# A hybrid decoder block on eight cores: the scan turned back on VectorE, gate 0's weights beside the memory's, head 0 in two parts

## The diff under test

It does seven things.
1. The scan's turn back (`unturn`) moves from GpSimd to VectorE, with the same six operations for each half.
2. Gate 0's weights get a place of their own, across the regions `lam` and `m`, instead of slot 3. SP sends the fill right after the memory's; it waits for the splits, for block 3's low part and for ScalarE's squares of block 3. Since the table of `mtab` and the last turned piece of `lam` lie over it, VectorE waits for gate 0's matmuls ahead of `mtab` 0, and ScalarE ahead of `lturn` 3.
3. Gate 3 loses its `lo` steps and so is projected in f32 by `project_whole` with the unsplit tokens (8 matmuls, each in two records).
4. Head 0: `wq` 0 and `score2` 0 become `wq_first` 0 and 1, `wqh` 0 and 1, `sch` 0 and 1. Each half of the head (128 queries) is projected, copied and scored by itself, and the first half of its contraction runs ahead of the second half of the transposes. VectorE finds the best eight of one half while the other is scored, and its selection stands ahead of `xe`.
5. Head 0's and all heads' first index is written straight into the list (one operation instead of two, and ahead of the others).
6. `out` 1 is cut in two: `out_more` (rows 4 and 5), then the first transposes, then rows 6 and 7.
7. `STEPS` is a new order throughout. Among it: block 5's low part ahead of block 4's rotation on VectorE, the memory's keys `mk` ahead of k 5, v 5 ahead of `mv` and gate 0 right behind it, `g` behind `score` on TensorE, all `mtab` pieces ahead of block 6's rotation.

The diff, with the table of steps cut to a few lines:

```diff
--- before.py
+++ after.py
@@ -103,7 +103,7 @@
-SLOT_OF = {"uq": 0, "k": 1, "v": 2, "mem": 3, ("gate", 0): 3, ("gate", 1): 5, ("gate", 2): 4, ("gate", 3): 3, "q": 5, "g": 0,
+SLOT_OF = {"uq": 0, "k": 1, "v": 2, "mem": 3, ("gate", 0): 6, ("gate", 1): 5, ("gate", 2): 4, ("gate", 3): 3, "q": 5, "g": 0,
@@ -122,46 +122,46 @@
...
-    ("memgain",), ("tokens", 4), ("fill", "mem"), ("k", 3), ("pool", ("rows", 4)), ("x", 7), ("x", 4), ("act", ("v", 3)), ("powers",), ("memdiag",),
...
-    ("gate", 3), ("bu", 1), ("g", 7), ("qkturn", 1), ("qkturn", 0), ("stateout",), ("ascore", 0), ("score",), ("dve", ("g", 7)),
...
+    ("fill", ("gate", 0)), ("u", 2), ("k", 3), ("pool", ("rows", 4)), ("pool", ("k", 4)), ("x", 7), ("x", 4), ("memdiag",), ("lo", "mem", 4, 4),
...
+    ("act", ("gate", 2)), ("gm", 7), ("carry",), ("scan", 0), ("unturn", 0, 0), ("unturn", 0, 1), ("lo", "g", 0, 4), ("v", 7), ("bu", 0),
...
+    ("lo", ("out", 1), 6, 2), ("out_half", 1), ("out", 0), ("out_more",), ("hturn", 0), ("out", 1), ("wq_first", 0), ("hturn", 1), ("sel", 0),
...
@@ -273,7 +273,7 @@
-    wf = {u: at("w", 16384 * SLOT_OF[u], "wf_" + "".join(str(x) for x in (u if isinstance(u, tuple) else (u,))), [P, KD, HALF]) for u in FILL_ORDER}
+    wf = {u: at(*(("w", 16384 * SLOT_OF[u]) if SLOT_OF[u] < NSLOT else ("lam", 6144)), "wf_" + "".join(str(x) for x in (u if isinstance(u, tuple) else (u,))), [P, KD, HALF]) for u in FILL_ORDER}
@@ -552,6 +552,10 @@
                     splits_done(sp)
+                elif unit == ("gate", 0):
+                    splits_done(sp)
+                    x_low(sp, 3)
+                    sp.wait_ge(sq_done, TURN_OF[3] + 1)
                 elif unit == ("gate", 2):
@@ -638,23 +642,6 @@
-            elif k == "unturn":
-                    pool.wait_ge(scanned, ct + 1)
-                        pool.wait_ge(x_ready, ct)
-                    pool.tensor_tensor(t0, wr, c, ALU.mult)
-                    pool.tensor_tensor(wr, t0, t1, ALU.subtract)
-...
@@ -791,6 +778,8 @@
+                if s[1] == 3:
+                    by_pe(act, ("gate", 0))
@@ -898,9 +887,16 @@
-                    by_pe(act, ("score2", s[1] - 2))
+                    by_pe(act, ("score2", s[1] - 2) if s[1] > 2 else ("sch", 1))
+            elif k == "wqh":
+                by_pe(act, s)
+                act.activation(q_t[0][:, s[1], :], bank(s)[:, 0:P], ACT.Copy).then_inc(main_out["act"], 1)
+            elif k == "sch":
+                act.wait_ge(hrs_done, 1)
+                by_pe(act, s)
+                act.activation(s_sb[:, s[1], :], bank(s)[:, 0:P], ACT.Copy, scale=one(H_RS)).then_inc(misc_out["act"], 1)
@@ -1179,10 +1175,14 @@
+            elif k == "out_more":
+                for kd in range(4, 6):
+                    parts_done(pe, ("out", 1), kd)
+                    three(bank(("out", 1)), lambda i: mer_t[:, kd, i, :], lambda i: wparts[("out", 1)][:, kd, :, 1 - i], False, False)
-                for kd in range(KD // 2, KD):
+                for kd in range(4 if s[1] == 0 else 6, KD):
@@ -1202,6 +1202,24 @@
+            elif k == "wq_first":
+                ps = free(("wqh", s[1]))
+                read_out(pe, ("hturn", 0))
+                fill_done(pe, ("wq", 0), 0)
+                for kd in range(KD // 2):
+                    pe.matmul(tile(ps, 0), tile(wf[("wq", 0)][:, kd, :], s[1]), h_t[:, kd, :], start=kd == 0, stop=False)
+            elif k == "wqh":
+                ps = bank(s)
+                read_out(pe, ("hturn", 1))
+                fill_done(pe, ("wq", 0), 1)
+                for kd in range(KD // 2, KD):
+                    mm = pe.matmul(tile(ps, 0), tile(wf[("wq", 0)][:, kd, :], s[1]), h_t[:, kd, :], start=False, stop=kd == KD - 1)
+                mm.then_inc(main_full, 1)
+            elif k == "sch":
+                ps = free(s)
+                read_out(pe, ("wqh", s[1]))
+                pe.wait_ge(keys_in, 16)
+                pe.matmul(tile(ps, 0), q_t[0][:, s[1], :], keys[:, s[1], :], start=True, stop=True).then_inc(misc_full, 1)
@@ -1409,6 +1427,7 @@
+                    by_pe(dve, ("gate", 0))
@@ -1493,6 +1512,23 @@
+            elif k == "unturn":
+                _, ct, half = s
+                c, sn = (etab[:, i, 4 * ct:4 * ct + 4, :].rearrange("p a b -> p (a b)") for i in range(2))
+                wr, wi = ws[:, ct, 0, :], ws[:, ct, 1, :]
+                t0, t1, t2 = (t[:, :] for t in scan_tmp)
+                if half == 0:
+                    dve.wait_ge(scanned, ct + 1)
+                    if ct:
+                        dve.wait_ge(x_ready, ct)
+                    tt(t0, wr, c, ALU.mult)
+                    tt(t1, wi, sn, ALU.mult)
+                    link(tt(t2, wr, sn, ALU.mult))
+                else:
+                    tt(wr, t0, t1, ALU.subtract)
+                    link(tt(wi, wi, c, ALU.mult))
+                    tt(wi, wi, t2, ALU.add).then_inc(x_ready, 1)
@@ -1593,24 +1629,27 @@
-                read_out(dve, ("score2", hd))
+                keys = [s_sb[:, 2 * hd + r, :] for r in range(2)]
+                    read_out(dve, ("score2", hd))
-                keys = [s_sb[:, 2 * hd + r, :] for r in range(2)]
-                first8(keys, top, topi, range(2))
+                    first8(keys, top, topi, range(2))
+                else:
+                    for r in range(2):
+                        read_out(dve, ("sch", r))
+                        first8(keys, top, topi, [r])
+                stt(idx[:, PK * hd:PK * hd + 1], topi[:, 0, 0:1], float(NK), topi[:, 1, 0:1], ALU.mult, ALU.add).then_inc(idx_ready, 1)
-                stt(chosen[:, 0:1], topf[:, 0, 0:1], float(NK), topf[:, 1, 0:1], ALU.mult, ALU.add)
-                dve.tensor_copy(idx[:, PK * hd:PK * hd + 1], chosen[:, 0:1]).then_inc(idx_ready, 1)
```

85 lines of the change are left out of this document (38 added, 47 removed), and 9 rows, old and new, of the table STEPS.

## The computation

```python
n = rms_norm(h, norm_mix)
z = n @ w_in      # q, k, v, g of retention; S5 input u; memory queries; three gates
ret = retention(rope(q), rope(k) * dk**-0.5, v)            # 4 heads of 128, decaying state
ret = rms(ret) * silu(g)
ssm = s5(u, ...)                                           # x = lam * x + B u ; y = Re(C x) + D u
mattn = softmax(q_m @ k_m.T / 8) @ v_m                     # 256 memory tokens
merged = sig(g_R) * (ret @ w_ret) + sig(g_S) * (glu(gelu(ssm)) @ w_s5) + sig(g_M) * (mattn @ w_mem)
h = h + merged @ w_out
xt = rms_norm(h, norm_ffn)
s = (xt @ w_q) . keys                                      # 8 heads, 2 halves, 128 keys each
idx, w = the 16 best of the sums of the two halves' top 16, softmax
h = h + sum over 8*16 of gelu(xt . peer_u[idx]) * w * peer_v[idx]
y = rms_norm(h, norm_final)
```

## The kernel as it stood

| | |
|---|---|
| time before, median of 3 runs | 685.09 us (684.96 to 686.84) |
| the profiled execution | 684.08 us, span of its slowest core (6) 682.3 us |
| spans of the 8 cores | 674.5 to 682.3 us, mean granted TensorE clock 0.887 to 0.904 |
| busy, share of the span | TensorE 78%, weight loads 40%, VectorE 66%, ScalarE 25%, GpSimd 33% |
| moved by DMA | 191.37 MB, of them 134.23 MB by the gathers' queue |
| chain of waits that ended last | DMA 31%, TensorE 29%, VectorE 25%, issue 7%, GpSimd 4%, ScalarE 3% |

### One profiled run, no edit

How to read it: one execution, slowest core, us unless ns; L and a number is a source line. 1 busy time by engine, 2 the same in 40 slices (tenths; PEclk the granted TensorE clock), 3 DMA queues, 4 the chain that set the end, 5 groups by cost and what they waited for, 6 DMA issues and landing times.

```text
span 682.3 us, 6399 instructions; the slowest of 8 cores (674.5 to 682.3 us)
## 1 busy us (share of the span) xinstructions
PE 531.8 (78%) x1998; PEld 275.9 (40%) x2018; DVE 452.5 (66%) x1113; ACT 170.0 (25%) x395; POOL 225.8 (33%) x204
## 2 busy tenths in 40 slices
PE   2999999999977999885975775766786776757765
PEld 0466566455455648852422232322332323223322
DVE  3889915999998577349477477476377386485434
ACT  4676452012032102241112022021021021021112
POOL 0137431200288002332533432332332342433310
PEclk9999989999988799997977876796776787887898
DMA  8996115559977274999999999999999999999993
GB/s 226 324 298 229 62 32 149 221 167 326 340 277 247 101 263 165 277 341 333 338 333 330 339 330 332 333 336 333 333 336 337 333 337 333 333 334 335 333 329 161
DMA packets 31137, 191.37 MB, mean 280 GB/s; under 512 B 3584, under 2 KB 3840, under 8 KB 9984
## 3 DMA queue, kind: packets, MB, share of 16 engines
q0 software_dynamic: 18432, 134.23, 58.3%
q1 hardware_dynamic: 11664, 55.03, 24.1%
q10 hardware_dynamic: 1008, 1.71, 1.1%
HBM read 190.43 MB, written 0.52 MB: 280 GB/s over the span
## 4 chain that ended last, share of the span: by engine, by line
DMA 31%; PE 29%; DVE 25%; issue 7%; POOL 4%; ACT 3%; SPq 0%; POOLq 0%; DVEq 0%; ACTq 0%
DMA rows<-in_experts,idx 25%; PE main L1004 11%; PE main L1202 4%; PE main L944 3%; PE main L943 3%; DVE junk L1656 3%; PE main L945 3%; DMA x_turned<-in_x_turned 2%; DMA wf_gate<-in_units 2%; DMA stage<-in_split_units 1%; DVE match L1642 1%; DVE match L1643 1%; DVE x_split L1292 1%; DVE chosen L1644 1%; PE misc L1138 1%
## 5 line engine op out<-in xcount | busy, mean ns | idle before, releaser
L1004 PE MATMUL main<-rows,diag 128*128 128x512 f32 x508 | 267.3, 690 | 109.9 <-ACT diag L715 109.9
L1656 DVE CUSTOM_DVE_ANT_0 junk<-rows,x_expert 128x1024 f32<-128x1024 f32 x128 | 154.3, 1226 | 128.2 <-DMA rows<-in_experts,idx 127.9
L685 POOL DMA_INDIRECT rows<-in_experts,idx x128 | 139.3, 1089 | 252.2 <-PE main L1004 194.9
L1004 PEld LDWEIGHTS main<-rows,diag 128*128 128x128 f32 x508 | 110.5, 222 | 266.8 <-issue 135.7
L943 PE MATMUL main<-w,x_split 128*128 128x512 bf16 (+1 forms) x183 | 64.9, 354 | 15.9 <-DVE w L1296 12.9
L917 ACT ACTIVATE gel<-hid 128x4 f32<-128x4 f32 (+2 forms) x37 | 7.6, 205 | 250.8 <-DVE hid L1656 250.8
L944 PE MATMUL main<-w,x_split 128*128 128x512 bf16 (+1 forms) x191 | 67.7, 354 | 0.5
L945 PE MATMUL main<-w,x_split 128*128 128x512 bf16 (+1 forms) x191 | 67.7, 354 | 0.1
L715 ACT ACTIVATE diag<-con,fac 128x128 f32<-128x128 f32 x127 | 41.0, 390 | 8.3 <-DVE fac L1258 8.1
L1301 DVE TENSOR_TENSOR wf_gate<-wf_gate 128x2048 bf16<-128x2048 f32 x12 | 32.2, 2699 | 8.2 <-DMA wf_gate<-in_units 8.2
L943 PEld LDWEIGHTS main<-w,x_split 128*128 128x128 bf16 x192 | 19.1, 100 | 32.4 <-issue 13.2
(11 more groups left out here) (364 smaller groups left out, 711.5 us busy)
## 6 DMA issues: line engine op xcount, KB each, us to landing
wf_gate<-in_units SPq DMA_DIRECT2D x12, 1024.0 KB, 11.4
wf_wq<-in_units SPq DMA_DIRECT2D x8, 1024.0 KB, 9.5
...
wf_out<-in_units SPq DMA_DIRECT2D x4, 1024.0 KB, 10.7
...
more_stage<-in_split_units SPq DMA_DIRECT2D x12, 256.0 KB, 10.4
...
```

The costliest lines, as they stand in the source:

```text
L685: pool.indirect_dma_start(buf[n % NBUF][:, :], None, ins["experts"], bass.IndirectOffsetOnAxis(idx[:, n:n + 1], 0)).then_inc(got[n % NBUF] ...
L1004: mm = pe.matmul(sum_ps[j][:, :], diag[:, n % 8, :], buf[n % NBUF][:, D + j * HALF:D + (j + 1) * HALF], start=False, stop=n == SLOTS - 2)
L1656: dve.tensor_tensor_reduce(junk[:, n % 2, :], buf[n % NBUF][:, 0:D], xe[:, :], 1.0, 0.0, ALU.mult, ALU.add, hid[:, n:n + 1]).then_inc(dott ...
```

## Expected

The expert gathers were taken as a stage of fixed length, so their start sets the time. Terms -9.4, -8.4 and -1.8 sum to -19.6, less 1.6 for hand-overs -18.0: 684.08 to 666.1 us, range 660 to 676.

## On the chip

The edit saved 2.6% of the run time.

The changed kernel takes 666.25 us (median of 4 runs, 664.97 to 667.84), the kernel before on the same chip 685.03 (4 runs, 681.98 to 686.84). The ratio is 0.9736, with a 95% interval of 0.971 to 0.9761: 18 us faster; 666.1 was forecast. In some executions the cores of one die run at a lower clock and the time is some per cent longer; those are left out of every time and ratio here. The profiled execution took 666.37 us, its span is 664.6 (682.3 before), and its slowest core is core 3, not core 6.

A forecast was written before the change was run, and what follows sets the result against it.

The forecast's parts named there:

- the shorter wait at block 5: TensorE waits about 1 us instead of 2.95 for block 5's low part and keeps its clock; without this, 4.6 us less gain.
- part 1: Up to the last table: early gate 0 weights and new order make the tables ready at 132.4 instead of 141.8, -9.4 us.
- part 2: From q's second low part to the first merged half: 74.3 us instead of 82.7, -8.4 us.
- rival 4: The fills' queue becomes the bound, parts 2 and 3 shrink to what the earlier start gives: -9.4, 674.7 us; chance 0.03.
- the step on TensorE's clock: Sign for the stretch before the merged half: TensorE's clock at 1.00 around 200 to 215 us.
- gate 3 in f32 is covered: Gate 3 on TensorE takes 7.1 instead of 5.2 us, +1.9, ending at 181; VectorE reads scores only at 189.
- The price of the turn on VectorE: Between the tables and merged half: two turns of six operations, 0.69 us each, add 8.3 us to VectorE.
- Rival 3: The scan's turns cost VectorE half of GpSimd's 28.6 us, 14.3 instead of 8.3: total -12.0, 672.1 us; chance 0.03.
- Part 3: Head 0, from out 1 to the selection and gathers: split projection and scores, x_expert moved behind, -1.8 us.
- The 1.6 us given back for hand-overs: Taken off the summed gain of -19.6 us for small hand-overs between engines that the steps leave out, giving -18.0.
- Rival 5: VectorE waits before mtab for gate 0; each microsecond past 114.2 costs one, at 135 the time is 687 us; chance 0.04.

The follow-up runs named there:

- e2: Changed kernel with gate 0's weights asked for only when the memory's projections are over, still into their own place: 670.39 us, ratio 0.991 to the kernel before.
- e1: Changed kernel with the two turns of the scan on GpSimd again, all orders as changed: 665.15 us, ratio 0.9823 to the kernel before.
- e3: Changed kernel with gate 3 in two bf16 parts again, two low parts more on VectorE: 668.37 us, ratio 0.9799 to the kernel before.
- e4: Changed kernel with head 0 projected and scored whole, out 1 in one piece, x_expert ahead of the selection: 666.12 us, ratio 0.9768 to the kernel before.
- e9: The changed kernel again without edit, on another chip: 664.13 us, ratio 0.9738 to the kernel before.
- e12: Changed kernel with gate 0 on TensorE behind u 6 and lam's turns instead of behind mv, fill still early: 670.52 us, ratio 0.9839 to the kernel before.

## Review

### Why the prediction came out right, and where it did not

The gain is made of the parts that it named, and the main step of each was taken back by itself: e2 gives back 11.6 us, e1 5.8, e3 4.2, e4 2.0. That is 23.6, where the whole change gives 17.9 by e9's ratio on its chip. The prices of single steps don't add up here: e1 and e3 load the same stretch, and each alone makes TensorE wait. Not tried by itself is what the shorter wait at block 5 is worth, 4.6 us in the forecast; e2 keeps it and its last table comes no earlier than before the change. That the total is met to 0.2 us is partly luck: on core 3 part 1 gave 2.15 us more than forecast and part 2 2.2 less.

| step | predicted | core 3 | all cores |
|---|---|---|---|
| block 5 starts | 83.9 | 83.0 | 82.0 to 84.8 |
| wait there | about 1 | 1.49 | 0.95 to 1.52 |
| gate 0 ends | 114.2 | 113.2 | first table 112.1 to 115.0 |
| VectorE idle ahead of the first table | 3 | 3.61 | |
| last table | 132.4 | 130.25 | 129.2 to 132.0 |
| q's second low part | 149.9 | 149.03 | 147.9 to 153.5 |
| scan 0 | 162.9 | 159.8 | 158.8 to 162.8 |
| second turn ends | 188.5 | 184.98 | 183.9 to 187.9 |
| TensorE's clock, 200 to 215 | 1.00 | 0.77 | 1.00 on five cores |
| merged half | 224.2 | 224.29 | 220.5 to 225.4 |
| selection behind it | 18.4 | 18.29 | 18.28 to 18.29 |
| first gather | 246 | 244.49 | 240.7 to 245.6 |

- **Part 1 was sized too small for the core that it was read from.** Forecast -9.4; from core 6 to core 3 it is -11.55, from the latest core to the latest -10.1, but on the mean of the cores -8.5, less than forecast. The steps came 0.9 us early at block 5, 1.0 at gate 0's end and 2.15 at the last table. (The prediction's list of steps adds up to 24.6 us, not 24.7, and gives gate 0 5.6 us where it takes 5.2 for such a step.) The mechanism held: no wait of gate 0's low part for DMA, a short one of VectorE for gate 0, and the clock at 1.00 from 86 to 92 (0.72 before). The core that I read it from was one of four with a late gate 0, at 123.6 to 125.4 for the first table against 118.7 to 121.0 on the others. After the change the cores lie within 3 us, which fits with the late fill being off the path.
- **The later fills don't all land in time.** Behind the tables VectorE waits for the weights of gate 2 or q on five of the eight cores, 0.46 to 2.63 us at a time, and on four of them q's second low part starts only at 152.4 to 153.5, where the prediction had 149.9. Core 3 has no such wait, and TensorE has at most 0.9 us of idle time in that whole stretch, so rival 4 did not come.
- **Part 2 was sized too large**, by the step on TensorE's clock ("1.00 around 200 to 215"). Forecast -8.4; measured -6.2 on core 3 and -7.2 on the mean. On the five cores without a low clock the stretch is 90.9 to 91.3 us, which is -8.1 against the mean of before. On core 3 the clock costs 3.4 us.
- **In part 2 the sum's two terms were both off.** From q's second low part to the merged half it has 69.0 us of VectorE's busy time and 5.3 us of idle time; core 3 shows 66.97 and 8.29, together 75.26 instead of 74.3. (The idle time left by the prediction's own numbers is 12.9 - 8.0 = 4.9, not 5.3.)
- **In part 2 the bound was named wrongly.** The sum counts VectorE's busy time and hand-overs and says that gate 3 in f32 is covered, with its 1.9 us on the path only "if VectorE were quicker than I think". TensorE has 0.35 us of idle time in 94, so its work is on the path, these 1.9 us too. That the result fits is because VectorE is almost level: two low parts more cost 4.2 us (e3).
- **The price of the turn on VectorE was right**: 12 operations at 0.68 to 0.69 us, 7.9 us, where 8.3 was taken. Rival 3 took 14.3, from the ratio of about 2 in the Trainium skill (GPSIMD Engine Reference, section 4.1). The trace agrees for one operation by itself (1.27 us on GpSimd in e1, 0.69 on VectorE in the change). But twelve operations at 1.27 are 15.2 us; the other 13.4 of the two turns' 28.6 were waiting and not work, a little under half and not "most", as the prediction has it.
- **Part 3 was right**: -1.8 to the selection on every core, and another 0.5 for the first index; e4 gives +2.0.
- **The 1.6 us given back for hand-overs** is a right number for a wrong reason, which is luck. Up to the third gather nothing was lost to hand-overs (-19.5 there, the sum of the parts being -19.6). The 1.8 us went on the way of the gathers, which on this core took 403.7 us and not 401.9. The mean over the cores shows no change in that length, so it is a difference between cores and not a cost of the change.
- **Rival 5** (VectorE in front of gate 0) was the right thing to fear: e12 reaches it with an order alone, at 5.4 to 6.9 us.
